# S5 mixer and mixture-of-experts layer: one weight matrix per load unit, and another closing order

## The chip, the core and the metric

The kernel runs on one NeuronCore of a Trainium2 chip. The metric is the device time of one execution in microseconds (us). The program is written instruction by instruction: every engine has its own stream, and the streams meet in semaphores. The engines are TensorE (PE in the rows, its weight loads PEld), VectorE (DVE), ScalarE (ACT), GpSimd (POOL) and SyncE (SP), which issues nearly all DMAs.

## What is computed

One layer for two groups of tokens, 128 context tokens and 256 latent tokens, with 1024 channels, in fp32: a bidirectional diagonal state-space mixer, then a mixture of experts. With the mixer and its scan left out, the second half is:

```python
h = rms_norm(x, norm_ffn) * (1 + sc2) + sh2
scores = sigmoid(h @ router_w)                 # 16 experts in 4 groups, 2 chosen
g = einsum("nd,edf->nef", t, w_gate)           # w_gate, w_up: (16, 1024, 1024)
u = einsum("nd,edf->nef", t, w_up)
a = silu(g) * u * combine[:, :, None]          # combine: the two weights of a token
y = einsum("nef,efd->nd", a, w_down)           # w_down: (16, 1024, 1024)
x = x + g2 * y
out = rms_norm(x, norm_final)
```

The three weight tensors of the experts are 192 MiB together and each byte is read once.

## The kernel before, in words

The first 320 us hold the mixer (adaLN weights, discretisation, scan, GLU) and the routing. Then come the experts, 0 to 15, in one loop of PE (line 1426) whose body holds two experts, an even and an odd one; eight rounds of it run. `expert` (L1355) does this for one expert:

- The tokens of the expert lie as `xgT`, 8 chunks of 128 channels by up to 96 tokens, in three tiles `t` of 32 tokens. If a register says that the expert has over 64 tokens, `third_gate_up` (L1344) first multiplies tile 2; otherwise a branch jumps over it.
- `gate_up` (L1322) multiplies tiles 0 and 1: for each chunk `k` four matmuls of 32 stationary columns, placed beside each other in the array, each over 512 moving columns (256 of gate and 256 of up). A fp32 matmul is two matmul instructions with a weight load each.
- `gather_x` (L1310) collects the next expert's tokens with one-hot matmuls; in between three pairs of transposes (L1380) turn the activations.
- `third_down` (L1349), also behind a branch, and `down` (L1329) multiply by the down weights, 256 moving columns per matmul.

ScalarE makes silu of the gate (L866) and VectorE the product with up (L1886). GpSimd scatters an expert's rows to `y2_d` in HBM (L597), and the last expert's rows stay on the chip.

Weights come in units of 1 MiB, 12 to an expert. Before, units 0 to 7 each hold chunk `k` of gate and of up, units 8 to 11 two chunks of down; each unit is two DMAs of 512 KB with rows of 4 KB. Units 0 to 5 have one buffer, 6 to 11 two (`unit_of`, L235). SP issues the loads in a fixed order (`load_unit` L442, `load_both` L471): of each expert units 6 to 11, then 0 to 5, each behind a wait for `unit_free`, which PE raises when it has used the unit up. PE waits for each unit's landing (`wait_unit`, L1338). For the last expert the order is the same, so the last bytes to arrive are those of units 0 to 5, chunks of gate and up. Behind all weights SP waits for the 15th scatter and loads `y2_d` back (`load_y2`, L486).

The close: ScalarE scales the first choice's rows (`first_choice`, L859), VectorE adds the second's, multiplies by the adaLN gate and adds the residual (`other_choice`, L1874; three operations of 1024 columns per token tile). PE spreads the last expert's rows over the tokens (L1450), and `combine` (L1936) multiplies each 256 columns of that by the gate and adds the sum made before. Then come the final norm (L1949) and the stores.

`modulate` (L1644) writes the normalised input `h2` of the router and the experts, on VectorE, in two halves of 512 columns per token tile.

Of the kernel before, what the change touches and what calls it, by code (L numbers as in the profile page):

```python
# [37 lines left out]
ALU = mybir.AluOpType  # L38
# [3 lines left out]
P = 128  # L42
D = 1024
KT = D // P
T_CTX, T_LAT = 128, 256
T = T_CTX + T_LAT
NT = T // P
# [10 lines left out]
NE, NGRP, EPG = 16, 4, 4  # L58
# [12 lines left out]
UNIT = 2048  # L71
NU = 12
SINGLE = 6
MAGIC = 12582912.0
LOG2E = 1.4426950408889634
LN2_HI, LN2_LO = 0.693359375, -2.12194440e-4
# [10 lines left out]
def build(nc, x_prompt, x_sample, c, state_re, state_im, c_ctx, norm_mix, norm_ffn, w_ada, b_ada,  # L87
# [7 lines left out]
    with ctx:  # L95
# [139 lines left out]
        def unit_of(u, odd):  # L235
            return odd_unit[(u - SINGLE - 1) % (NU - SINGLE)] if odd and u >= SINGLE else ring[:, u, :]
# [84 lines left out]
        def landed(u, odd):  # L321
            return ld_odd[u - SINGLE] if odd and u >= SINGLE else ld_unit[u]

# [12 lines left out]
        def _(sp):  # L336
# [83 lines left out]
            for t in range(1, NT):  # L420
                load_x_again(t, ld_xagain)
            load_mod(1, ld_mod2)
            sp.dma_start(rw, router_w.rearrange("(k p) e -> p k e", p=P)).then_inc(ld_route, 16)
# [18 lines left out]
            def load_unit(u, i, odd):  # L442
                def of_pair(w):
                    return w[0].rearrange("(i two) p n -> two i p n", two=2)[int(odd), bass.ds(i, 1)]
                for h in ((1, 0) if u == KT else (0, 1)):
                    if u < KT:
                        src = of_pair((w_gate, w_up)[h])[:, u * P:(u + 1) * P, :]
                    else:
                        k = 2 * (u - KT) + h
                        src = of_pair(w_down)[:, k * P:(k + 1) * P, :]  # L450
                    sp.dma_start(unit_of(u, odd)[:, h * D:(h + 1) * D], src.rearrange("a p n -> (a p) n")
                                 ).then_inc(landed(u, odd), 16)

            sp.wait_ge(pe_yT, 6)
            for u in (0, 1, 5):
# [13 lines left out]
            load_unit(6, 0, True)  # L469

            def load_both(before, i, odd):  # L471
                for u in range(SINGLE, NU):
                    sp.wait_ge(unit_free, before + (int(odd) * NU + u + 1 - 2 * NU))
                    load_unit(u, i, odd)
                for u in range(SINGLE):
                    sp.wait_ge(unit_free, before + (int(odd) * NU + u + 1 - NU))
                    load_unit(u, i, odd)
            for u in range(SINGLE):
                sp.wait_ge(unit_free, u + 1)
                load_unit(u, 0, True)  # L480
            with sp.Fori(1, NE // 2) as i:
                for odd in (False, True):
                    load_both(i * (2 * NU), i, odd)
            sp.wait_ge(y_sent, 16 * (NE - 1))

            def load_y2():  # L486
# [139 lines left out]
        def _(act):  # L626
# [236 lines left out]
            def expert(it, last=False):  # L863
                for t in range(TT):
                    act.wait_ge(unit_free, it * NU + KT)
                    act.activation(sg[:, t, :], ps[t][:, 0:256], ACT.Silu).then_inc(silu_done, 1)  # L866
                act.wait_ge(at_ps, it * TT + 2)
                act.activation(aT[:, 0:2, :, :], ps[7][:, :].rearrange("p (t c n) -> p t c n", t=2, c=2), ACT.Copy
                               ).then_inc(at_ev, 1)
                act.wait_ge(at_ps, it * TT + 3)  # L870
                act.activation(aT[:, 2, :, :], ps[4][:, 256:512].rearrange("p (c n) -> p c n", c=2), ACT.Copy
                               ).then_inc(at_ev, 1)
                if last:
                    for t in range(NT):
                        first_choice(t, 1)
                act.wait_ge(unit_free, it * NU + NU)
                act.wait_ge(y_free, it + 1)
                if last:
                    act.activation(y_last[:, 0:2, :], ps[3][:, :].rearrange("p (t n) -> p t n", t=2), ACT.Copy
                                   ).then_inc(act_y_last, 1)  # L880
                    act.activation(y_last[:, 2, :], ps[4][:, 0:256], ACT.Copy).then_inc(act_y_last, 1)
                else:
                    rows_of_slots()

# [35 lines left out]
        def _(pe):  # L920
# [398 lines left out]
                if end == KT:  # L1319
                    last.then_inc(xt_ps, 1)  # L1320

            def gate_up(k, t, odd):  # L1322
                w = unit_of(k, odd).rearrange("p (a n) -> p a n", a=2)
                for j in range(4):
                    last = pe.matmul(ps[t][32 * j:32 * j + 32, :], xgT[:, k, 32 * t:32 * t + 32],  # L1325
                                     w[:, :, 256 * j:256 * j + 256], start=(k == 0), stop=(k == KT - 1))
                return last

            def down(kk, t, odd):  # L1329
# [7 lines left out]

            def wait_unit(u, it, two, odd):  # L1338
                if u < SINGLE:
                    pe.wait_ge(ld_unit[u], it * 32 + 32)  # L1340
                else:
                    pe.wait_ge(landed(u, odd), two * 16 + 32)

            def third_gate_up(it, two, odd):  # L1344
                for k in range(KT):
                    wait_unit(k, it, two, odd)
                    gate_up(k, 2, odd)

            def third_down(it, two, odd):  # L1349
                for kk in range(KT):  # L1350
# [4 lines left out]
            def expert(it, two, e, odd, count=None):  # L1355
# [8 lines left out]
                for k in range(KT):  # L1364
                    wait_unit(k, it, two, odd)
                    gate_up(k, 0, odd)
                    gate_up(k, 1, odd).then_inc(unit_free, 1)
                if odd:
                    with pe.If(e < NE - 2):
                        gather_x(it + 1, 0, 5)  # L1370
# [2 lines left out]
                for t in range(TT):  # L1373
                    pe.wait_ge(prod_done, it * TT + (TT + t + 1))
                    if t == 2:
                        pe.wait_ge(y_ev, it * 12 + 12)
                    for c2 in range(2):
                        out = ps[7][:, 256 * t + P * c2:256 * t + P * c2 + P] if t < 2 else \
                            ps[4][:, 256 + P * c2:256 + P * c2 + P]
                        last = pe.transpose(out, act_a[:, t, c2 * P:(c2 + 1) * P], ident[:])  # L1380
                    last.then_inc(at_ps, 1)
                if odd:
                    with pe.If(e < NE - 2):
# [71 lines left out]
        def _(dve):  # L1455
# [181 lines left out]
            def v_part(d, r):  # L1637
# [3 lines left out]
                (negated if r else minus)(to).then_inc(dve_v, 1)  # L1641
                dve.wait_ge(dve_v, 2 * d + r + 1)

            def modulate(t, src, dst, rows4, done):  # L1644

                for b in range(2):
                    c2 = slice(512 * b, 512 * b + 512)
                    step(stt(dst[:, t, c2], src[:, t, c2], stat[:, 4 + t:5 + t], rows4[b], ALU.mult, ALU.mult))
                    tt(dst[:, t, c2], dst[:, t, c2], rows4[2 + b], ALU.add).then_inc(done, 1)
            columns(0)  # L1650
            w_rest(0)
            w_first(1)
# [221 lines left out]
            def other_choice(t, loads):  # L1874
                dve.wait_ge(act_mo, NT * (loads - 1) + t + 1)
                m = y2c[0][:, t, :]
                stt(m, y2c[1][:, t, :], cmb[:, 1, t:t + 1], m, ALU.mult, ALU.add).then_inc(dve_mix, 1)
                dve.wait_ge(dve_mix, 2 * (NT * (loads - 1) + t) + 1)
                tt(m, m, gate2[:, 1 if t else 0, :], ALU.mult).then_inc(dve_mix, 1)
                dve.wait_ge(dve_mix, 2 * (NT * (loads - 1) + t) + 2)  # L1880
                tt(m, m, x1[:, t, :], ALU.add).then_inc(dve_pre, 1)

            def expert(it, next_but_one, last_of_round=False, last=False):
                for t in range(TT):
                    dve.wait_ge(silu_done, it * TT + (t + 1))
                    tt(act_a[:, t, :], sg[:, t, :], ps[t][:, 256:512], ALU.mult).then_inc(prod_done, 1)  # L1886
                if not last_of_round:
                    evict_x(it + 1)
                if next_but_one is not None:
                    find_tokens(next_but_one)  # L1890
                if last:
                    dve.wait_ge(ld_gate, 64)
# [42 lines left out]

            def combine(t):  # L1936
                dve.wait_ge(pe_back, t + 1)
                for j in range(4):
# [14 lines left out]
            dve.wait_ge(dve_pre, NT)  # L1953
            combine(0)
            combine(1)
            mean_square(0)
# [32 lines left out]
```

## Time and profile before

| what | value |
|---|---|
| runs | 814.47, 815.2 and 821.3 us; median 815.2 |
| profiled execution, its own time as its page gives it (its span) | 817.2 us |
| PE matmul busy | 748.4 us, 92% |
| PE weight load busy | 412.8 us, 51% |
| VectorE, ScalarE, GpSimd busy | 305.3, 187.4 and 38.3 us |
| moved by DMA | 261.09 MB, 320 GB/s over the span |

A row of a window gives the stretch, its length, each engine's busy time with the number of its instructions in brackets, the granted clock of TensorE (1.00 is 2.4 GHz, 0.50 is 1.2 GHz), the busy share of the DMA engines, and GB/s. "issue" as a releaser means that the engine waited for nothing that the profile shows. A row of the DMA queues gives packets, MB, and share of the 16 engines; the kind "instruction" is the transfer of program code.

### The profile page before, as it was taken

The numbers are of one execution on the slowest core, as the hardware profiler recorded it, in microseconds if no ns is written. First come the engines' busy times: TensorE is split into PE (matmuls) and PEld (weight loads), VectorE is DVE, ScalarE is ACT, GpSimd is POOL, SyncE is SP. The second block draws the span as 40 slices with busy tenths as digits, with TensorE's granted clock in tenths as the row PEclk, the third lists the DMA queues.
The fourth block names the chain that finished last, engine by engine and source line by source line (L and its number), as shares of the span: only waits on it lengthen the run. The fifth ranks groups of instructions, "written<-read, shape, count | busy, mean of one in ns | idle before, by whom it ended". The sixth has DMA issues, their size and how long they took to land.

```text
span 817.2 us, 22876 instructions
## 1 busy us (share of the span) xinstructions
PE 748.4 (92%) x9776; PEld 412.8 (51%) x9777; DVE 305.3 (37%) x803; ACT 187.4 (23%) x394; POOL 38.3 (5%) x102
## 2 busy tenths in 40 slices
PE   6899877789999988989999999999999999998982
PEld 6454553474654466635653644644636544653431
DVE  6799669996022264111211111201111111211147
ACT  5534431200032133022111021201112021202123
POOL 2000000000010001100000000000000000000000
PEclk9999998957999977999999999999999999999997
DMA  8920469820149995999999999999999999999941
GB/s 328 392 91 2 186 245 384 340 91 23 35 157 348 331 374 193 404 409 407 411 410 410 409 411 410 410 410 410 411 410 406 411 410 410 410 410 410 403 180 79
DMA packets 73230, 261.09 MB, mean 320 GB/s; under 512 B 10668, under 2 KB 10716, under 8 KB 70104
## 3 DMA queue, kind: packets, MB, share of 16 engines
q1 hardware_dynamic: 71032, 257.17, 80.1%
q0 software_dynamic: 1552, 2.99, 1.0%
q8 instruction: 42, 0.69, 0.3%
q10 hardware_dynamic: 592, 0.14, 0.1%
q14 instruction: 12, 0.10, 0.0%
HBM read 252.49 MB, written 9.17 MB: 320 GB/s over the span
## 4 chain that ended last, share of the span: by engine, by line
PE 80%; DVE 10%; DMA 4%; issue 3%; ACT 2%; ACTq 1%; POOL 0%; SPq 0%; DVEq 0%; POOLq 0%
PE ps L1325 28%; PE ps L1332 14%; PE ps L1317 10%; PE ps L1231 7%; PE ps L1046 5%; DMA ring<-in_moe_w_up 4%; DVE sreg L1709 3%; PE ps L1291 3%; PE ps L1167 3%; DVE scan_t L1701 3%; PE ps L1104 2%; PE ps L1380 1%; PE ps L1404 1%; PE ps L1034 1%; PE ps L939 1%
## 5 line engine op out<-in xcount | busy, mean ns | idle before, releaser
L1325 PE MATMUL ps<-ring,vreg 128*32 128x512 f32 x1952 | 216.7, 597 | 11.3 <-DMA ring<-in_moe_w_up 4.9
L1325 PEld LDWEIGHTS ps<-ring,vreg 128*32 128x32 f32 x1952 | 63.2, 110 | 156.1 <-issue 143.6
L1886 DVE TENSOR_TENSOR vreg<-vreg,ps 128x256 f32<-128x256 f32 x48 | 17.3, 417 | 218.7 <-ACT vreg L866 218.7
L1317 PEld LDWEIGHTS ps<-vreg,sreg 128*128 128x128 f32 x720 | 82.7, 192 | 12.6 <-issue 12.6
L1317 PE MATMUL ps<-vreg,sreg 128*128 128x96 f32 x720 | 86.0, 276 | 0.0
L1904 DVE COPY vreg<-ps 32x256 f32<-32x256 f32 x90 | 38.1, 424 | 100.5 <-PE ps L1332 98.2
L889 ACT ACTIVATE vreg<-ps 32x256 f32<-32x256 f32 x90 | 33.6, 373 | 140.4 <-PE ps L1332 138.5
L1332 PE MATMUL ps<-ring,vreg 128*32 128x256 f32 x1088 | 61.0, 380 | 0.4 <-issue 0.4
L1231 PE MATMUL ps<-ring 128*128 128x512 f32 x128 | 59.0, 620 | 1.5 <-issue 0.7
L866 ACT ACTIVATE vreg<-ps 128x256 f32<-128x256 f32 x48 | 15.0, 385 | 194.9 <-PE ps L1325 194.9
L1709 DVE TENSOR_TENSOR sreg<-sreg,scan_t 128x128 f32<-128x128 f32 x190 | 46.6, 284 | 2.1
L1332 PEld LDWEIGHTS ps<-ring,vreg 128*32 128x32 f32 x1088 | 35.0, 110 | 23.3 <-issue 0.8
L1046 PE MATMUL ps<-ring,sreg 128*128 128x512 f32 x96 | 43.0, 599 | 1.4 <-DVE sreg L1623 1.4
L1231 PEld LDWEIGHTS ps<-ring 128*128 128x128 f32 x128 | 25.0, 199 | 31.9 <-issue 30.8
L1701 DVE TENSOR_TENSOR scan_t<-a,sreg 128x256 f32<-128x256 f32 x95 | 37.1, 416 | 1.1
L1871 DVE COPY vreg<-ps 128x480 f32<-128x480 f32 x16 | 10.5, 658 | 71.7 <-PE ps L1317 69.5
L1332 PE MATMUL ps<-sreg,vreg 128*32 128x256 f32 x576 | 33.1, 381 | 0.0
L1046 PEld LDWEIGHTS ps<-ring,sreg 128*128 128x128 f32 x96 | 17.7, 190 | 23.0 <-issue 22.5
L1167 PE MATMUL ps<-sreg,vreg 64*64 64x32 f32 (+1 forms) x1024 | 25.2, 265 | 3.5 <-issue 3.2
L1291 PE MATMUL ps<-ring 128*128 128x512 f32 x64 | 27.6, 592 | 0.0
L1167 PEld LDWEIGHTS ps<-sreg,vreg 64*64 64x64 f32 x1024 | 24.1, 180 | 5.7 <-issue 5.4
L1332 PEld LDWEIGHTS ps<-sreg,vreg 128*32 128x32 f32 x576 | 18.9, 111 | 12.7 <-issue 0.6
(312 smaller groups left out, 730.8 us busy)
## 6 DMA issues: line engine op xcount, KB each, us to landing
ring<-in_moe_w_gate SPq DMA_DIRECT2D x112, 512.0 KB, 13.0
ring<-in_moe_w_up SPq DMA_DIRECT2D x112, 512.0 KB, 14.2
ring<-in_moe_w_down SPq DMA_DIRECT2D x64, 512.0 KB, 11.1
ring<-in_w_ada SPq DMA_DIRECT2D x16, 1024.0 KB, 7.5
sreg<-in_moe_w_down SPq DMA_DIRECT2D x32, 512.0 KB, 12.0
ring<-in_w_ada SPq DMA_DIRECT2D x16, 512.0 KB, 11.9
ring<-in_ssm_w_glu SPq DMA_DIRECT2D x8, 1024.0 KB, 13.4
tmat<-in_moe_w_down SPq DMA_DIRECT2D x16, 512.0 KB
```

What stands on the lines that cost most here:

```text
L889: act.activation(yrow[32 * t:32 * t + 32, 256 * j:256 * j + 256], src, ACT.Copy).then_inc(y_ev, 1)
L1046: last = pe.matmul(ps[4 + m % 4][:, :], hT[:, k, (m // 2) * P:(m // 2 + 1) * P], win[:, k, (m % 2) * 512:(m % 2 + 1) * 512], start=(k == 0 ...
L1167: last = pe.matmul(y_out(bank_of(i), i, n, o, cols), v, states_of(a, d, r, g, first_col - 1 + 2 * d, cols), start=False, stop=(d == 1 and ...
L1231: last = pe.matmul(ps[GLU_BANK[m] + part][:, :], lhs, ring[:, GLU_SLOT[k], col:col + 512], start=(k == 4), stop=(k == 3))
L1291: last = pe.matmul(ps[GLU_BANK[m] + part][:, :], yT_lat[:, k, P:2 * P], ring[:, GLU_SLOT[k], col:col + 512], start=(k == 4), stop=(k == 3))
L1317: last = pe.matmul(bank[:, col * CAP:(col + 1) * CAP], h2[:, t, k * P:(k + 1) * P], onehot[:, t, :], start=(t == 0), stop=(t == NT - 1))
L1325: last = pe.matmul(ps[t][32 * j:32 * j + 32, :], xgT[:, k, 32 * t:32 * t + 32], w[:, :, 256 * j:256 * j + 256], start=(k == 0), stop=(k == ...
L1332: last = pe.matmul(ps[3 + t // 2][32 * dj:32 * dj + 32, 256 * (t % 2):256 * (t % 2) + 256], aT[:, t, c2, 32 * j:32 * j + 32], unit_of(KT + ...
L1701: step(tt(scan_t[:, st, :, :].rearrange("p x (d g) -> p x d g", d=2), A4, chunk_states(f[st] - 1, b[st] + 1, "xdg"), ALU.mult), False)
L1709: step(tt(to, to, tb, ALU.add), False)
L1886: tt(act_a[:, t, :], sg[:, t, :], ps[t][:, 256:512], ALU.mult).then_inc(prod_done, 1)
L1904: cp(yrow[32 * t:32 * t + 32, 256 * j:256 * j + 256], src).then_inc(y_ev, 1)
```

## The change

- Units 0 to 3 hold a quarter of gate each, 4 to 7 a quarter of up, 8 to 11 a quarter of down. A unit is one DMA of 1 MiB; each partition gets two neighbouring rows of the matrix, 8 KB in one piece.
- So chunk `2q + h` of the channels is rows `256q + 2p + h`. `modulate` writes `h2` in that order (through `prod`, with a wait behind each half), the router's weights are loaded in it, and the transposes of the activations read every second column.
- Gate and up have matmuls of their own, each over 256 columns instead of one over 512.
- Of each expert SP loads units in the order 6, 7, 9, 8, 10, 11, 0 to 5. The last expert has the order 6, 7, 0 to 5, 8 to 11.
- `other_choice` is one operation; the multiplication by the gate and the residual add are done in `combine`, behind the add of the last expert's rows. ScalarE scales the first choice after it has copied the last expert's rows out. The wait for the gate's load stands ahead of `combine`.

```diff
+LAST_ORDER = (6, 7, 0, 1, 2, 3, 4, 5, 8, 9, 10, 11)
+QU = 4
...
+            sp.dma_start(rw.rearrange("p (q h) e -> p q (h e)", h=2),
+                         router_w.rearrange("(q p h) e -> p q (h e)", p=P, h=2)).then_inc(ld_route, 16)
...
-                for h in ((1, 0) if u == KT else (0, 1)):
-                    if u < KT:
-                        src = of_pair((w_gate, w_up)[h])[:, u * P:(u + 1) * P, :]
-                    else:
-                        k = 2 * (u - KT) + h
-                        src = of_pair(w_down)[:, k * P:(k + 1) * P, :]
-                    sp.dma_start(unit_of(u, odd)[:, h * D:(h + 1) * D], src.rearrange("a p n -> (a p) n")
-                                 ).then_inc(landed(u, odd), 16)
+                which, q = divmod(u, QU)
+                src = of_pair((w_gate, w_up, w_down)[which])[:, q * 2 * P:(q + 1) * 2 * P, :]
+                sp.dma_start(unit_of(u, odd), src.rearrange("a (p h) n -> (a p) (h n)", h=2)
+                             ).then_inc(landed(u, odd), 16)
...
-                for u in range(SINGLE, NU):
-                    sp.wait_ge(unit_free, before + (int(odd) * NU + u + 1 - 2 * NU))
+                for u in (6, 7, 9, 8, 10, 11):
+                    if u != 8:
+                        sp.wait_ge(unit_free, before + (int(odd) * NU + u + 1 - 2 * NU))
...
+            load_both((NE - 2) * NU, NE // 2 - 1, False)
+            for u in LAST_ORDER:
+                sp.wait_ge(unit_free, (NE - 1) * NU + u + 1 - (NU if u < SINGLE else 2 * NU))
+                load_unit(u, NE // 2 - 1, True)
...
-            def gate_up(k, t, odd):
-                w = unit_of(k, odd).rearrange("p (a n) -> p a n", a=2)
+            def gate_up(u, h, t, odd):
+                part, q = divmod(u, QU)
                 for j in range(4):
-                    last = pe.matmul(ps[t][32 * j:32 * j + 32, :], xgT[:, k, 32 * t:32 * t + 32],
-                                     w[:, :, 256 * j:256 * j + 256], start=(k == 0), stop=(k == KT - 1))
+                    last = pe.matmul(ps[t][32 * j:32 * j + 32, 256 * part:256 * part + 256],
+                                     xgT[:, 2 * q + h, 32 * t:32 * t + 32],
+                                     unit_of(u, odd)[:, h * D + 256 * j:h * D + 256 * j + 256],
+                                     start=(u == 0 and h == 0), stop=(q == QU - 1 and h == 1), skip_group_check=True)
...
-                for k in range(KT):
-                    wait_unit(k, it, two, odd)
-                    gate_up(k, 0, odd)
-                    gate_up(k, 1, odd).then_inc(unit_free, 1)
+                for u in range(2 * QU):
+                    wait_unit(u, it, two, odd)
+                    for h in range(2):
+                        for t in range(2):
+                            last = gate_up(u, h, t, odd)
+                    last.then_inc(unit_free, 1)
...
-                        last = pe.transpose(out, act_a[:, t, c2 * P:(c2 + 1) * P], ident[:])
+                        last = pe.transpose(out, act_a[:, t, :].rearrange("p (n c) -> p c n", c=2)[:, c2], ident[:])
...
-                    step(stt(dst[:, t, c2], src[:, t, c2], stat[:, 4 + t:5 + t], rows4[b], ALU.mult, ALU.mult))
-                    tt(dst[:, t, c2], dst[:, t, c2], rows4[2 + b], ALU.add).then_inc(done, 1)
+                    step(stt(prod, src[:, t, c2], stat[:, 4 + t:5 + t], rows4[b], ALU.mult, ALU.mult))
+                    tt(dst[:, t, c2].rearrange("p (q h n) -> p q h n", q=2, h=2), by_unit_rows(prod),
+                       by_unit_rows(rows4[2 + b]), ALU.add).then_inc(done, 1)
+                    dve.wait_ge(done, 2 * t + b + 1)
...
-                stt(m, y2c[1][:, t, :], cmb[:, 1, t:t + 1], m, ALU.mult, ALU.add).then_inc(dve_mix, 1)
-                dve.wait_ge(dve_mix, 2 * (NT * (loads - 1) + t) + 1)
-                tt(m, m, gate2[:, 1 if t else 0, :], ALU.mult).then_inc(dve_mix, 1)
-                dve.wait_ge(dve_mix, 2 * (NT * (loads - 1) + t) + 2)
-                tt(m, m, x1[:, t, :], ALU.add).then_inc(dve_pre, 1)
+                stt(m, y2c[1][:, t, :], cmb[:, 1, t:t + 1], m, ALU.mult, ALU.add).then_inc(dve_pre, 1)
...
-                    step(tt(x1[:, t, c2], back_of(t, j), gate2[:, 1 if t else 0, c2], ALU.mult), j == 3)
+                    step(tt(m[:, c2], back_of(t, j), m[:, c2], ALU.add), j == 3)
                 if t == 0:
                     dve.sem_inc(dve_back, 1)
-                tt(x1[:, t, :], x1[:, t, :], y2c[0][:, t, :], ALU.add).then_inc(dve_x2, 1)
+                step(tt(m, m, gate2[:, 1 if t else 0, :], ALU.mult))
+                tt(x1[:, t, :], x1[:, t, :], m, ALU.add).then_inc(dve_x2, 1)
```

## Rows read from the trace of the kernel before

**Rows 1.** Head of the page.
```profile
span 817.2 us, 22876 instructions
```

**Rows 2.** Windows: all before the loop, loads with 8 KB rows, the loop's second round.
```profile
0.00:319.90 319.90, 278.96 (x4408) 172.60 (x4409) 204.46 (x579) 91.89 (x184) 9.79 (x35) 0.90 0.59 221
...
120.00:130.00 10.00, 3.97 (x136) 1.88 (x140) 10.00 (x42) 0.00 (x0) 0.00 (x0) 0.81 1.01 419
...
379.50:433.90 54.40, 54.14 (x620) 28.66 (x620) 9.81 (x25) 10.44 (x25) 2.91 (x8) 1.00 1.03 410
```

**Rows 3.** Chain that ended last, in order of time, first rounds of the loop.
```profile
319.98 13.94 PE ps L1325 x128
...
348.95 2.14 issue
351.10 14.78 PE ps L1325 x120
...
379.56 13.94 PE ps L1325 x128
...
399.66 7.04 PE ps L1332 x128
...
433.99 6.19 PE ps L1325 x53
```

**Rows 4.** The same chain at the end of the loop.
```profile
710.14 13.83 PE ps L1325 x128
...
733.22 15.28 DMA ring<-in_moe_w_up
...
779.79 5.40 PE ps L1325 x48
...
788.10 8.84 PE ps L1332 x128
...
797.84 2.17 issue
```

**Rows 5.** Groups of PE and DVE instructions by line and shape.
```profile
L1325 PE MATMUL ps<-ring,vreg 128*32 128x512 f32 x1952 | 216.7, 597 | 11.3 <-DMA ring<-in_moe_w_up 4.9 <-issue 4.9 <-DVE vreg L1872 1.4
...
L1332 PE MATMUL ps<-ring,vreg 128*32 128x256 f32 x1088 | 61.0, 380 | 0.4 <-issue 0.4
...
L1380 PE MATMUL ps<-ident,vreg 128*128 128x128 f32 x96 | 13.4, 274 | 1.0 <-DVE vreg L1886 1.0
...
L1649 DVE TENSOR_TENSOR sreg<-sreg 128x512 f32<-128x512 f32 x6 | 4.1, 691 | 0.2
```

**Rows 6.** DMA queue of program code, stretch 0 to 318, then 318 to 368.
```profile
q8 instruction: 34, 0.56, 0.7%
...
q8 instruction: 6, 0.10, 0.8%
```

**Rows 7.** DMA queues, stretch 368 to 796: the two largest (q8 has no row).
```profile
q1 hardware_dynamic: 46170, 168.08, 98.4%
q0 software_dynamic: 1216, 2.79, 1.7%
```

**Rows 8.** Timeline of PE before the loop: start, length, instructions [idle before them].
```profile
112.84 2.28 PE L1104 MATMUL ps<-ring 64*64 64x100 f32 x93 [0.67 <-issue]
...
123.38 0.52 PE L1128 MATMUL ps<-vreg,tmat 64*16 64x64 f32 x20 [3.42 <-issue]
...
129.85 0.62 PE L1134 MATMUL ps<-dskip,i 32*16 32x64 f32 x15 [2.65 <-issue]
...
162.93 0.85 PE L1153 MATMUL ps<-ring,tmat 64*64 64x64 f32 x42 [4.28 <-issue]
```

**Rows 9.** Timeline of the close: ScalarE, then VectorE.
```profile
787.67 3.22 ACT L861 ACTIVATE ring<-ring,cmb 128x1024 f32<-128x1024 f32 x3
...
798.95 1.23 DVE L1881 TENSOR_TENSOR ring<-ring,sreg 128x1024 f32<-128x1024 f32 x1
...
801.72 1.42 DVE L1940 TENSOR_TENSOR sreg<-ps,gate 128x256 f32<-128x256 f32 x4 [1.55 <-PE ps L1450]
```

More of the change, by code:

```diff
@@ L422, in _ @@
             load_mod(1, ld_mod2)
-            sp.dma_start(rw, router_w.rearrange("(k p) e -> p k e", p=P)).then_inc(ld_route, 16)
+            sp.dma_start(rw.rearrange("p (q h) e -> p q (h e)", h=2),
+                         router_w.rearrange("(q p h) e -> p q (h e)", p=P, h=2)).then_inc(ld_route, 16)
             sp.dma_start(rb, router_b.rearrange("(a e) -> a e", a=1).broadcast_to((P, NE))).then_inc(ld_route, 16)
@@ L480, in _ @@
                 load_unit(u, 0, True)
-            with sp.Fori(1, NE // 2) as i:
+            with sp.Fori(1, NE // 2 - 1) as i:
                 for odd in (False, True):
                     load_both(i * (2 * NU), i, odd)
+            load_both((NE - 2) * NU, NE // 2 - 1, False)
+            for u in LAST_ORDER:
+                sp.wait_ge(unit_free, (NE - 1) * NU + u + 1 - (NU if u < SINGLE else 2 * NU))
+                load_unit(u, NE // 2 - 1, True)
             sp.wait_ge(y_sent, 16 * (NE - 1))
@@ L872, in expert @@
                                ).then_inc(at_ev, 1)
-                if last:
-                    for t in range(NT):
-                        first_choice(t, 1)
                 act.wait_ge(unit_free, it * NU + NU)
@@ L881, in expert @@
                     act.activation(y_last[:, 2, :], ps[4][:, 0:256], ACT.Copy).then_inc(act_y_last, 1)
+                    for t in range(NT):
+                        first_choice(t, 1)
                 else:
@@ L1339, in wait_unit @@
                 if u < SINGLE:
-                    pe.wait_ge(ld_unit[u], it * 32 + 32)
+                    pe.wait_ge(ld_unit[u], it * 16 + 16)
                 else:
-                    pe.wait_ge(landed(u, odd), two * 16 + 32)
+                    pe.wait_ge(landed(u, odd), two * 8 + 16)
             def third_gate_up(it, two, odd):
-                for k in range(KT):
-                    wait_unit(k, it, two, odd)
-                    gate_up(k, 2, odd)
+                for u in range(2 * QU):
+                    wait_unit(u, it, two, odd)
+                    for h in range(2):
+                        gate_up(u, h, 2, odd)
             def third_down(it, two, odd):
@@ L1363, in expert @@
                         third_gate_up(it, two, odd)
-                for k in range(KT):
-                    wait_unit(k, it, two, odd)
-                    gate_up(k, 0, odd)
-                    gate_up(k, 1, odd).then_inc(unit_free, 1)
+                for u in range(2 * QU):
+                    wait_unit(u, it, two, odd)
+                    for h in range(2):
+                        for t in range(2):
+                            last = gate_up(u, h, t, odd)
+                    last.then_inc(unit_free, 1)
                 if odd:
@@ L1642, in v_part, with by_unit_rows @@
                 dve.wait_ge(dve_v, 2 * d + r + 1)
+            def by_unit_rows(a):
+                return a.rearrange("p (q n h) -> p q h n", q=2, h=2)
             def modulate(t, src, dst, rows4, done):
@@ L1891, in expert @@
                 if last:
-                    dve.wait_ge(ld_gate, 64)
                     for t in range(NT):
@@ L1937, in combine @@
                 dve.wait_ge(pe_back, t + 1)
+                m = y2c[0][:, t, :]
                 for j in range(4):
                     c2 = slice(256 * j, 256 * j + 256)
-                    step(tt(x1[:, t, c2], back_of(t, j), gate2[:, 1 if t else 0, c2], ALU.mult), j == 3)
+                    step(tt(m[:, c2], back_of(t, j), m[:, c2], ALU.add), j == 3)
                 if t == 0:
                     dve.sem_inc(dve_back, 1)
-                tt(x1[:, t, :], x1[:, t, :], y2c[0][:, t, :], ALU.add).then_inc(dve_x2, 1)
+                step(tt(m, m, gate2[:, 1 if t else 0, :], ALU.mult))
+                tt(x1[:, t, :], x1[:, t, :], m, ALU.add).then_inc(dve_x2, 1)
             def mean_square(t):
@@ L1953, in _ @@
             dve.wait_ge(dve_pre, NT)
+            dve.wait_ge(ld_gate, 64)
             combine(0)
```

## The prediction

> **What bounds the kernel now.** I read the head of the page first (span 817.2 us, [rows 1]), then the chain that ended last, then the windows of the stretches in it, then the queues of the DMAs, and last the timeline of the close. The chain runs through PE from 319.98, where the first expert begins, to the end of the last down product at 796.94. In the second round of the loop PE is busy 54.14 of 54.4 us [rows 2]: the experts are bound by PE's instructions. At the same time the DMA engines are full at 410 GB/s. An expert of two tiles takes PE 27.2 us (54.43 for the pair from 379.56 to 433.99, [rows 3]), and its 12.58 MB take 30.7 us at that rate. So PE lives on what was loaded ahead, and at the end of the loop this is used up: there the chain goes over to weight loads (733.22 on, [rows 4]), and the last gate and up wait for the last bytes. Behind 796.94 come 20 us of close, set by VectorE from 801.72 on [rows 9].
>
> What decides here, I think, is in the queue of program code. Up to 318 us it moved 34 packets, 0.56 MB, so 16.5 KB each [rows 6], and PE ran 4408 matmul instructions and 4409 weight loads [rows 2]: 259 instructions to a packet. In the first rounds of the loop 6 more packets came, and from 368 to 796 none: the queue has no row there [rows 7]. The loop was fetched once and then stayed on the chip.
>
> **Change, part 1: the loop's code grows.** A round of two two-tile experts runs 620 + 620 instructions [rows 2]. Jumped over are, per expert, tile 2 of gate and up (8 chunks x 4 matmuls x 2 instructions, with as many weight loads: 128) and tile 2 of down (128). The body is 1240 + 2 x 256 = 1752 instructions, 6.8 packets. Gate and up now take two matmuls where one stood, 128 instructions more for each of three tiles, 768 more in a round. The body becomes 2520, or 9.7 packets. No row shows a loop of this size. The rows show that 7 packets, 115 KB, stay; 128 KB is the next round size, and 9.7 packets (160 KB) are over it. A body that overruns its store from front to back loses each packet before it comes round again, so I take it that all of it is fetched anew in each of the eight rounds.
>
> What a fetch costs is seen before the loop. During loads with 8 KB rows (120 to 130, 419 GB/s, [rows 2]) PE stood still 3.42, 2.65 and, a little later, 4.28 us with nothing to wait for; with the queues idle, 0.67 [rows 8]. Two of these standstills end at 123.38 and 129.85, one packet apart: 6.5 us from packet to packet while loads fill the queues. Code with 256 columns per matmul runs 128 matmuls and 128 loads, one packet, in 7.04 us [rows 3], so it hides the next fetch just about. Jumped code hides nothing. In a two-tile expert the jump over tile 2 of gate and up was half a packet and is now 256 instructions, a whole one. In the first round the shorter jump of the second expert was followed by a stop of 2.14 us at 348.95 [rows 3]. The jump over tile 2 of down is half a packet, 3.2 us, but it comes behind the gather and its transposes, whose 108 instructions run 6.2 us (393.50 to 399.66, [rows 3]) against 2.7 us for fetching them; I take nothing for it.
>
> So the jump costs between 0.67 (queues idle) and 6.5 us (nothing hidden). I take the middle, 3.6, since the row nearest to it, 2.14, is for half the jump. Behind such a stop the matmuls are slow for a while: 120 of them took 14.78 us at 351.10, where at 13.94 for 128 they take 13.07 [rows 3], so 1.7 more. That is 5.3 us for each of 13 experts (three of 16 run their third tile and don't jump; the first of these starts at 433.99): 69. The first round has already paid 59.58 - 54.43 = 5.15 [rows 3]; 64 is left. The seven jumps back to the loop's start now go to code that is gone: from nothing to 2.17 each (the stop behind the jump out of the loop, 797.84, [rows 4]); with half of it, 8. Sum of part 1: +72. Its bounds: 7 x 5.15 = 36 if a round costs what the first cost, and 13 x 8.2 - 5 + 15 = 117.
>
> The Trainium skill ("Runtime: NRT & Kernel Launch", Instruction fetch mechanics) says two things that point different ways. It gives PE an instruction memory of 128 KiB, filled in order in blocks of 16 KiB, by which this loop would not stay. It also calls the cost of crossing a block mostly hidden, which by itself would make the time that of rival 1. The standstills of 2.65 to 4.28 us under full queues speak against the second.
>
> **Part 2: the matmuls themselves.** A tile's gate and up were 64 matmul instructions of 512 columns, 13.94/2 = 6.97 us; they are now 128 of 256 columns, which take 7.04 at the rate of down [rows 3]: +0.07, and +2.5 for the 35 tiles (16 x 2 + 3). Bounds: -1 (a contiguous row instead of two pieces) and +5.
>
> **Part 3: loads and the end of the loop.** One DMA instead of two per unit halves SP's issues, and rows of 8 KB move at 419 instead of 410 GB/s [rows 2]. In the middle this gains nothing, as PE is the bound. At the end it matters: from 710.14 to 796.94 the last three experts take 86.8 us [rows 4]; without waits they take 2 x 27.2, then 13.94 for the last gate and up, 2.9 from there to down (785.19 to 788.10) and 8.84: 80.1. That is -6.7, whether by faster loads, by the new order of the last expert (down behind gate and up on SP's queue, with only the read-back of `y2_d` behind it) or because a slower PE lets the loads run ahead. If part 1 holds, it is the last of these, and the new order gains nothing of its own. The read-back waits for the 15th scatter, as before. Unit 9 ahead of 8 costs at most one load, 2.5 us at 419 GB/s, and only where PE is at the loads' heels; 0.
>
> **Part 4: the close.** Per token tile `combine` has one more operation of 1024 columns, 1.23 us [rows 9], on the path: +3.7. Two of the three operations of `other_choice` go, but they ended ahead of PE's rows anyway (1.55 us idle before 801.72). In exchange ScalarE's scaling (3.22) now starts when it has copied the last rows, 0.9 us behind down; VectorE's last add of 1.28 ends about 5.4 behind down, while `combine` began 4.8 behind it: +0.6. Sum +4.3; were the order kept, 0. The wait for the gate's load is long met.
>
> **Part 5: small edits.** The modulating add reads every second column: 0.69 us each [rows 5], two of six on the way to the routing; between 0 and +1.4, I take 0, as the element count stays. Its new wait holds only VectorE's next half, some hundredths. The transposes (13.4 us in all, [rows 5]) read every second column: 0 to +13, I take 0; no row parts such a read from a plain one. The router's weights come long before their use.
>
> **Sum.** 817.2 + 72 + 2.5 - 6.7 + 4.3 = 889.3 us for the profiled execution. The median of the runs is 2.0 below its time: 887. With the bounds of part 1 the forecast's own range is 851 to 932.
>
> **Rivals.**
> 1. The loop stays on the chip, or its fetches hide behind 7-us packets. For it: no row shows a loop that didn't stay, and 7.04 is over 6.5. Against it: the stops in [rows 8]. Then 817.2 + 2.5 - 6.7 + 4.3 - 2.0 = 815.3: no change, as the close gives back what the last experts gain. If the wider rows also brought no speed, the last gate and up would still wait: up to 822.
> 2. The other side: the code stays and the loads, 3% faster, keep ahead of PE to the end. Then the idle time before gate and up goes, DMA and issue (of 11.3 us, [rows 5], 4.9 as "issue" beside the 6.7 above), the last down runs at the 7.04 of others instead of 8.84, matmuls of 256 columns cost nothing, and only the 3.7 of the close is paid: 817.2 - 6.7 - 4.9 - 1.8 + 3.7 - 2.0 = 805.5. It decides from where the code fits; for it speaks that the loads are full and late at 733.22, against it that the stops of 4.9 are mostly such as the first round's.
> 3. Every packet stops PE, as 8 KB rows hold the queues longer: 72 more packets at 3.4 us, or two thirds of them once the loads have gaps: about 1000.
>
> **Chances.** Forecast 0.67, rival 1 0.20, rival 2 0.08, rival 3 0.05. The first rests on counts and on stops seen in three places; what is open is the store's size. Under 1% this kernel's measurement can't tell a change from none. Faster by over 1%: 0.08 (rival 2); within 1%: 0.20 (rival 1); slower: 0.72. The range of 811 to 932 takes in rival 1 and leaves out rivals 2 and 3 and the forecast's own tails.
>
> **What would show it.** In the new profile: code packets all through the loop, some 70 more than the 6 of [rows 6]; "issue" stops of PE behind the jumps, and a clock under 1.00 in the steady stretch; two-tile experts of 31 to 36 us instead of 27.2; DMA busy share under 1 there; no wait for `w_up` at the end; two 1.23-us operations behind each of the last adds. If the code queue shows no packet in the loop, part 1 is wrong and the time is that of rivals 1 or 2.

## The result and the profile after

The changed kernel takes 941.8 us (median, 939.3 to 943.7), the kernel before 814.9 beside it: a ratio of 1.150, 95% interval 1.146 to 1.155. It is slower by 127 us, where 72 + 2.5 - 6.7 + 4.3 had been forecast, and it lies above the range. Some executions of these kernels fall into a slower state, and the medians and ratios below are of the others. The profiled execution has a span of 940.8 us, 123.6 more than [rows 1].

The program code's queue is read first, as the prediction rests on it. In the windows 0 to 318, 318 to 368 and 368 to 796, as in [rows 6, 7] (packets, MB, share of 16 engines):

```profile
q8 instruction: 34, 0.56, 0.7%
...
q8 instruction: 7, 0.11, 0.9%
...
q8 instruction: 61, 1.00, 0.9%
```

Where the kernel before had no row, 61 packets came; one round, from 465.9 to 543.4, has 11 of them. The 9.7 forecast left out waits and branches, and packets that the loop touches in part. The chain through the loop, beside [rows 3]:

```profile
382.98 7.04 PE ps L1337 x128
390.02 4.86 issue
394.88 1.08 PE ps L1328 x6
395.96 4.54 issue
400.50 16.59 PE ps L1328 x250
...
430.37 0.63 PE ps L1328 x8
431.00 5.10 issue
436.10 15.47 PE ps L1328 x248
...
464.85 0.49 issue
465.33 0.63 PE ps L1328 x7
465.96 3.89 issue
469.85 22.35 PE ps L1328 x377
```

The first expert of a round stops twice, once behind the branch back to the loop's start (390.02) and once six matmul instructions later (395.96); the second stops once (431.00). So the first takes 40.4 us (390.02 to 430.37) and the second 34.5, against 27.2 before. Between 318 and 916 us the chain has 20 such stops, of 89.5 us in all: 7 that come first behind the branch back (31.9 us) and 13 behind the jump over tile 2 of gate and up (57.6 us). A stop does not stand at the branch itself: 8 matmuls run behind the jump of the second expert (430.37), and 7 behind the branch back where a three-tile expert follows and nothing is jumped over (465.33). There the code at the branch's target was at hand, and the code behind it was not. In a two-tile round both branches lie ahead of the first stop (390.02), so which of the two it belongs to can't be read there. Behind each stop the matmuls are slow. Windows of the stop at 395.96 and of what follows (seventh figure: granted clock, then the share of the DMA engines and GB/s):

```profile
396.00:400.50 4.50, 0.00 (x0) 0.00 (x0) 0.00 (x0) 0.00 (x0) 0.00 (x0) 0.50 0.67 262
400.50:404.00 3.50, 3.50 (x36) 2.05 (x39) 0.00 (x0) 0.00 (x0) 0.36 (x2) 0.50 0.02 5
404.00:408.00 4.00, 4.00 (x64) 2.55 (x60) 0.00 (x0) 0.00 (x0) 0.00 (x0) 0.77 0.72 242
408.00:412.00 4.00, 4.00 (x82) 2.67 (x77) 0.00 (x0) 0.00 (x0) 0.00 (x0) 1.00 1.02 383
```

TensorE idles, the clock is granted at 0.50 (1.2 GHz), stays there for 3.5 us of work and is at 1.00 (2.4 GHz) from 408 on. On the chain, 4419 gate and up matmuls (all but the 61 that ran ahead of their expert's first stop) took 277.8 us; at the rate of an expert that never stopped (384 in 20.72) they take 238.4, so 39.4 us are lost behind the stops, where the windows show the lower clock.

The loop runs from 322.56 to 915.24, so it is 592.7 us long against 477.0 (319.98 to 796.94): +115.7. The loop starts 2.6 later. The rest lies behind the last down (beside [rows 4, 9]):

```profile
908.08 7.16 PE ps L1337 x128
916.14 2.02 issue
918.17 2.98 PE ps L1458 x24
921.27 1.43 DVE ring L1949 x4
922.83 1.24 DVE ring L1952
924.09 1.22 DVE sreg L1953
...
936.09 1.28 DVE ring L1962
```

Each tile's sum has two operations behind it in place of one, and the close takes 25.6 us in place of 20.3: +5.3. No gate or up waits for `w_up` any more.

### The profile page after: what moved, and what is told of

Same layout as the page of the kernel before. It is cut to its first block, busy times and chain, and to the rows that moved or that the text cites. A ratio compares the mean times of both kernels' runs of the same rounds, so it can differ in the third digit from the quotient of the medians.

```text
span 940.8 us, 26868 instructions
## 1 busy us (share of the span) xinstructions
PE 788.8 (84%) x12016; PEld 507.2 (54%) x12017; DVE 301.9 (32%) x800; ACT 187.4 (20%) x394; POOL 38.3 (4%) x102
## 4 chain that ended last, share of the span: by engine, by line
PE 77%; issue 11%; DVE 9%; ACT 2%; DMA 1%; SPq 0%; DVEq 0%; ACTq 0%
PE ps L1328 30%; PE ps L1337 13%; PE ps L1320 9%; PE ps L1234 6%; PE ps L1049 5%; DVE sreg L1722 3%; PE ps L1294 3%; PE ps L1170 3%; DVE scan_t L1714 2%; PE ps L1107 1%; PE ps L1388 1%; PE ps L1412 1%; PE ps L975 1%; PE ps L1037 1%; PE ps L942 1%
## 5 line engine op out<-in xcount | busy, mean ns | idle before, releaser
L1328 PE MATMUL ps<-ring,vreg 128*32 128x256 f32 x3904 | 252.5, 418 | 91.6 <-issue 90.0
L1328 PEld LDWEIGHTS ps<-ring,vreg 128*32 128x32 f32 x3904 | 145.4, 120 | 197.8 <-issue 135.1
L1337 PE MATMUL ps<-ring,vreg 128*32 128x256 f32 x1088 | 60.4, 380 | 0.0
L1337 PEld LDWEIGHTS ps<-ring,vreg 128*32 128x32 f32 x1088 | 34.5, 110 | 22.7
L589 POOL TENSOR_TENSOR pool_tick<-ident 1x1 f32<-1x1 f32 x30 | 5.5, 183 | 502.1 <-DVE vreg L1912 418.7
## 6 DMA issues: line engine op xcount, KB each, us to landing
ring<-in_ssm_w_glu SPq DMA_DIRECT2D x8, 1024.0 KB, 13.4
```

What stands on the lines that cost most here:

```text
L1328: last = pe.matmul(ps[t][32 * j:32 * j + 32, 256 * part:256 * part + 256], xgT[:, 2 * q + h, 32 * t:32 * t + 32], unit_of(u, odd)[:, h * D ...
L1337: last = pe.matmul(ps[3 + t // 2][32 * dj:32 * dj + 32, 256 * (t % 2):256 * (t % 2) + 256], aT[:, t, c2, 32 * j:32 * j + 32], unit_of(KT + ...
```

## Experiments

Two theories stood against each other. A: the loop's code has outgrown what stays on the chip, so that it is fetched anew in each round. B and C: something else in the change makes the stops, the 8 KB rows (B) or what is executed, more and smaller matmuls (C). Ratios go against the kernel before on the same chip, whose median there was 815 to 823 us.

**fit_512: the change with its matmuls 512 columns wide again.** Units are renumbered (unit 2q gate, unit 2q + 1 up), so that both lie side by side:

```diff
-                which, q = divmod(u, QU)
+                which, q = (u % 2, u // 2) if u < KT else (2, u - KT)
...
-                    last = pe.matmul(ps[t][32 * j:32 * j + 32, 256 * part:256 * part + 256],
-                                     xgT[:, 2 * q + h, 32 * t:32 * t + 32],
-                                     unit_of(u, odd)[:, h * D + 256 * j:h * D + 256 * j + 256],
...
+                w = pair_of(q, odd)
+                for j in range(4):
+                    last = pe.matmul(ps[t][32 * j:32 * j + 32, :], xgT[:, 2 * q + h, 32 * t:32 * t + 32],
+                                     w[:, :, h * D + 256 * j:h * D + 256 * j + 256],
```

> The changed kernel with one thing given back: units numbered so that a gate matrix and an up matrix of the same rows lie next to each other, so that one matmul takes 512 columns from both again. 8 KB rows, order of the last loads and closing stay. Theory A (the loop's code outgrew what stays on chip): the body is back at 1752 TensorE instructions, no instruction packets of TensorE in the loop (82 in the changed kernel), no issue stop of 2 us or more but the first one; time 814.9 - 6.7 (no DMA wait at the end) + 5.3 (close) = 813.5 us, 808 to 818. Rival B (the 8 KB rows, through their transfers, make the stops): issue stops stay at some 20, time 925 to 945.

819.6 us beside 818.8; ratio 1.0007 (0.996 to 1.0053). The code queue is back at 42 packets. The loop lasts 472.1 us (320.40 to 792.46), 4.9 less than before, and 25.5 us follow it, 5.3 more. 8 KB rows don't make the stops, and what the new loads gain, the new close takes.

**split_only: the kernel before with gate and up in two matmuls each.**

```diff
-                for j in range(4):
-                    last = pe.matmul(ps[t][32 * j:32 * j + 32, :], xgT[:, k, 32 * t:32 * t + 32],
-                                     w[:, :, 256 * j:256 * j + 256], start=(k == 0), stop=(k == KT - 1))
+                for a in range(2):
+                    for j in range(4):
+                        last = pe.matmul(ps[t][32 * j:32 * j + 32, 256 * a:256 * a + 256],
+                                         xgT[:, k, 32 * t:32 * t + 32], w[:, a, 256 * j:256 * j + 256],
...
```

> The kernel before with one thing changed: gate and up of a unit in two matmuls of 256 columns in place of one of 512; rows of 4 KB, load order, closing as before. Theory A: body of 2520 instructions, stops as in the changed kernel, 814.9 + 115.7 = 931 us, 915 to 940. Variant A2 (packets are slow because they queue behind 8 KB rows): the same number of stops, each clearly shorter than 4.5 us, 870 to 905. Rival B (8 KB rows alone): 35 executions-worth of 0.07 us = 817 us, no stops.

934.4 us, ratio 1.138 (1.131 to 1.145). 123 code packets, and stops of the same pattern (4.87 and 4.03 in one round's first expert, 5.36 in its second). This one edit is nearly the whole loss, and rows of 4 KB hold the packets up as long as rows of 8 KB.

**dead_768, dead_32, dead_128: the kernel before with code that never runs.** B is out, C is not: more matmuls are also more executed. Here the executed matmuls are those of before.

```diff
                     with pe.If(count > 64):
                         third_gate_up(it, two, odd)
+                        with pe.If(count > 383):
+                            for _ in range(3):
+                                third_gate_up(it, two, odd)
```

> The kernel before with 768 TensorE instructions more in the loop's code that are never executed: three more third-tile gate and up blocks inside each of the two branches that two-tile experts skip, behind a count above 383 that no expert has. Matmuls executed, their widths, loads and closing stay; the jumps are as many (one more in the three-tile expert alone) but longer. Theory A (the extent of the code decides): instruction packets in the loop, 13 to 20 stops of 2 us or more, 870 to 930 us. Rival C (what is executed decides: more and smaller matmuls): no stops, 814 to 818 us.

970.0 us, ratio 1.183 (1.177 to 1.189), 123 packets, 21 stops of 2 us or more, 99.3 us in all: theory A, and over the 870 to 930 us that I expected of it, probably because the longer jumps pass a whole packet. C is out. The two smaller ones put k = 2 and 8 blocks of `gate_up` into the first expert's branch alone:

> The kernel before with two gate and up blocks (32 TensorE instructions and a branch) more in the code that two-tile even experts skip, never executed. By where the stops lie in the changed kernel the loop begins about 24 instructions ahead of a packet's end, so that the loop of before touches 8 packets, the last with some 60 instructions to spare. Theory A with room for 8 packets: still 8, no packets in the loop, 815 to 819 us. Rival (room is for less than 8, and before only just escapes by another count): stops, over 860 us.

> The same with eight gate and up blocks (128 instructions and a branch): 1880 in the loop, which touch 9 packets. Theory A with room for 8 packets: everything is fetched anew each round, 12 to 20 stops of 2 us or more, 870 to 940 us: a cliff, not a slope. Rival (the cost grows with what does not fit: one packet in nine): one stop of 4 to 5 us per round, 840 to 860 us.

901.2 and 907.5 us beside 818.9 (one run each). The time of dead_128 came as expected (with 10 stops of 2 us or more in the loop, where 12 to 20 had been expected); dead_32 did not. In its chain a jump right behind the branch back costs two fetches in a row:

```profile
376.07 10.11 issue
386.18 16.68 PE ps L1325 x128
...
416.06 1.81 issue
...
445.01 5.97 issue
450.98 1.93 PE ps L1325 x7
452.91 2.42 issue
```

From 368 to 796 there were 53 packets, and one round (521.8 to 597.7) has nine. So 32 instructions that never run cost 82 us. My count of the room left (60) was wrong: with waits and branches, the compiled loop of before has 1805 instructions, not 1752, and counted in packets of 256 from the program's start it reaches from 34.80 to 41.84; with dead_32 to 41.98. That would still be eight packets, but nine were fetched, so the packets begin earlier than this count has it. The stops give an estimate of how much: in no_jump, below, TensorE passes 10 matmuls behind the branch back before it stops, where the count has 24 up to the packet's end, so 14 matmuls with their loads, 28 instructions, too many. By that the loop of before ends at 41.95, inside its eighth packet, and that of dead_32 at 42.09, in a ninth. The loop lay within 34 instructions of a cliff.

**dead_32_shift: the same 32 instructions, the loop moved.** 36 transposes more stand ahead of the loop:

```diff
             pe.wait_ge(dve_oh_last, 1)
+            for _ in range(36):
+                pe.transpose(ps[3][0:CAP, 0:P], oh_last[:, 0, :], ident[:])
             for t in range(NT):
```

> The kernel with 32 instructions never executed, and 36 transposes more ahead of the loop (each done again at once by those that were there), which push the loop's first instruction some 70 instructions on, out of the last tenth of its packet. The loop has 1839 instructions as in the run that took 901 us. Theory G (what counts is how many packets of 256 the loop touches, and there is room for 8): it touches 8 again, no packets in the loop, and the time is that of before with some 4 us of transposes: 819 to 825 us. Rival (the number of instructions counts, or the branch in it): 12 stops as before the shift, 895 to 910 us.

819.6 us beside 817.0 (one run each). Queues from 368 to 796, and the window of the same stretch:

```profile
q1 hardware_dynamic: 46180, 168.12, 98.4%
...
q8 instruction: 1, 0.02, 0.0%
```

```profile
368.00:796.00 428.00, 414.75 (x4780) 209.87 (x4776) 75.94 (x173) 76.51 (x170) 20.34 (x55) 1.00 1.00 399
```

The reader is to see one packet in place of 53, and a clock of 1.00. Nothing was taken out of the loop; it only begins in another place. What counts is the number of packets that the loop touches: eight stay, nine are all fetched again.

**no_jump: the changed kernel with tile 2 computed for every expert** (both experts called without `n`, so the two branches and the load of the counts go).

> The changed kernel with the third tile computed for every expert, so that no branch in the loop is taken but the one back to its start. The 13 two-tile experts get 6.9 + 3.5 us of matmuls more each (gate and up 20.7 against 13.8, down 10.50 against 7.04): +135 us of work. Theory E (a packet is fetched while the one before it runs, and only a jump makes TensorE wait): stops at the way back alone, one or two per round, 7 to 14 in all, none in odd experts: 15 to 50 us of stops less, 1000 to 1045 us. Rival (each packet of the loop stops TensorE, 8 to 10 per round): 60 stops or more, over 1150 us.

986.1 us (one run). The loop is still fetched in each round, 11 packets from 480.5 to 561.7, yet:

```profile
398.75 0.84 PE ps L1328 x10
399.59 4.01 issue
403.60 21.93 PE ps L1328 x374
...
431.75 10.50 PE ps L1337 x192
442.25 20.72 PE ps L1328 x384
...
469.20 10.50 PE ps L1337 x192
479.69 0.84 PE ps L1328 x10
480.54 4.04 issue
```

One stop per round, seven in all, of 25.7 us; the other ten packets of a round are hidden. 135 us more of work cost 44 us more of time, and the run lies below the 1000 to 1045 us expected: the stops shrank by 63.8 us, where 15 to 50 had been expected. Theory E holds: packets that are run through in order stop nothing here, and the stops come behind taken branches alone.

**thin_stream: the changed kernel with 128 of 2048 columns of each unit loaded from the third expert on (expert 2)**, so that the weight stream is gone and the experts compute with old columns.

```diff
-                sp.dma_start(unit_of(u, odd), src.rearrange("a (p h) n -> (a p) (h n)", h=2)
+                sp.dma_start(unit_of(u, odd)[:, 0:n], src.rearrange("a (p h) n -> (a p) (h n)", h=2)[:, 0:n]
```

> The changed kernel with the weights of experts 3 to 16 loaded in part alone: 128 of the 2048 columns of each unit, the same number of issues, so that the stream of 8 KB rows is gone from the loop (the experts compute with old columns; the time is of matmuls, waits and packets alone). Code, jumps and packets stay. Theory F (a packet takes long because it stands behind the weight stream in the queues): the same 20 stops, each 1 to 3 us in place of 4.5, 880 to 910 us. Rival (a packet's way takes 4 to 5 us whatever else moves): 930 to 945 us.

885.9 us (one run); 123 packets and 20 stops as in the changed kernel, of 46.6 us in place of 89.5. Chain and window:

```profile
422.25 2.28 issue
424.53 13.59 PE ps L1328 x248
...
522.57 2.58 issue
525.78 2.90 issue
528.68 15.88 PE ps L1328 x250
```

```profile
368.00:860.00 492.00, 446.94 (x6958) 299.37 (x6946) 70.89 (x170) 76.22 (x175) 20.34 (x55) 0.96 0.12 36
```

A stop has two halves: some 2.3 us that remain with the queues near idle (36 GB/s), and 2.1 us more that come with the weight stream. Behind the single short stop of 422.25 the matmuls are not slow either: 248 in 13.59 us, 13.4 at the full rate, and the granted clock is 1.00 from the stop to 432. In the changed kernel, behind the 5.10 us of 431.00, it is 0.50 for the first 3.5 us of work; and here too, behind the two stops from 522.57 on, it is 0.50 (528.7 to 532.0), and 250 matmuls take 15.88.

**close_only: the kernel before with the changed close.** The edits to `other_choice`, `combine` and ScalarE's order of the change, nothing else.

> The kernel before with the changed closing alone: down's rows added to the other choice first, gate and residual behind it. By the prediction +4.3 us, by the two traces of before and after +5.3: 819 to 820.5 us. Rival D (the two more operations per tile are hidden, and the longer close of the changed kernel came from the slow clock of its TensorE at the end): 815 to 816 us.

823.2 us beside 818.8, ratio 1.0068 (1.0031 to 1.0104), so +2.5 to +8.5 us: slower, as predicted; the size is within the interval. In the trace 24.9 us follow the last down in place of 20.3, +4.7, and two operations of 1.24 and 1.22 us stand behind each tile's adds, so rival D is out; the last down itself took 7.16 us in place of 8.84, of which more is said in the last section.

**fit_old_close and fit_rows: of the change, what might be worth keeping.** fit_old_close is fit_512 with the close of before; fit_rows also takes the load order of before for the last expert.

> fit_512 with the closing of the kernel before: of the change, the 8 KB rows and the order of the last loads stay, units paired for 512 columns. Theory: no packet in the loop, no DMA wait for the last experts (-6.7 us by the chain of before) and no +4.7 to +5.3 us in the close: 808 us beside a kernel before at 815, a ratio of 0.990 to 0.994. Rival (the weight stream, not the order, sets the end, and what is saved at the last loads is lost at the start): ratio 0.998 to 1.002.

> fit_old_close with the load order of before for the last expert too, so that of the change the 8 KB rows alone stay. Theory H (the order of the last loads removed the DMA waits): in the chain the two last experts wait for up or down rows again, 4 to 7 us in all, 812 to 819 us. Rival (rows of 8 KB, which move 420 GB/s against 410, arrive early enough by themselves): no wait of over 1 us for a load in the last experts, 808 to 814 us.

fit_old_close: 818.5 us beside 818.9, ratio 0.9971 (0.9933 to 1.001), between the two expectations and not resolved. fit_rows (one run): 818.1 beside 817.0. Time that TensorE waits for `w_up` in the window 700 to 800, in before and in fit_rows:

```profile
PE ps L1325 <- DMA ring<-in_moe_w_up: 4.9, 7, 1.2
```

```profile
PE ps L1330 <- DMA ring<-in_moe_w_up: 1.6, 1, 1.6
```

In fit_512 the row is gone. Neither expectation of fit_rows held for the waits: by these traces 8 KB rows, with the units that come with them (421 GB/s in the loop's second round against 410 in [rows 2]), took 3.3 of the 4.9 us, the order the last 1.6.

**fit_shift: a version that beats both.** fit_old_close, with the loop pushed into a fresh packet by transposes that run where TensorE waits for VectorE:

```diff
+            for _ in range(16):
+                pe.transpose(ps[3][:, 0:P], ident[:], ident[:])
             transpose_h2(2)
...
+            for _ in range(14):
+                pe.transpose(ps[3][:, 0:P], ident[:], ident[:])
             pe.wait_ge(oh_early, 1)
```

> fit_old_close with 30 transposes more in two places ahead of the loop where TensorE waits for VectorE (14 ahead of the first gather, 16 ahead of the third tile's transposes), which push the loop's start 60 instructions on, into a fresh packet as in the shifted run. Theory G: still 8 packets, and the stops of the first round (0.78, 1.05 and 2.73 us in fit_old_close; none in the shifted run) are gone; with the 4.9 us that the loop of fit_512 has already saved at the last loads, a ratio of 0.989 to 0.995. Rival (the first stops only move, or the transposes cost at the start what is saved): ratio 0.996 to 1.001.

811.2 us beside 823.0, ratio 0.986 (0.982 to 0.991), a little better than expected. The stop of 2.73 us in the first round is gone; 1.03 of another is left. From the start of the first expert to the end of the last down it takes 468.9 us against 477.0:

```profile
320.40:789.30 468.90, 462.54 (x5296) 250.19 (x5296) 85.08 (x197) 89.49 (x198) 28.52 (x67) 1.00 0.97 402
```

Neither edit is seen to gain by itself: fit_old_close, with the rows alone, was not resolved from before, and in dead_32_shift, which has a shift and rows of 4 KB, TensorE came to the weights early and waited longer for them (4.9 in before); in fit_shift this row is gone. The shift with rows of 4 KB and without the dead code was not run. Waits of TensorE in the loop of dead_32_shift:

```profile
PE ps L1325 <- DMA ring<-in_moe_w_up: 8.7, 11, 1.5
PE ps L1325 <- issue: 2.5, 7, 0.4
```

So the 8 KB rows together with the shift are worth 1.4% here, while the loop stays within eight packets.

## Why the prediction was wrong

**Part 1, the mechanism, was right; its size was not.** The code did outgrow its place, and 61 packets came where [rows 7] had none. The sum gave +72, the loop shows +115.7. Three terms carry the difference:

- *The jump back.* Seven at half of 2.17 were to cost 8 us; they cost 31.9, 4.6 each (25.7 in no_jump, 3.7 each, where no other branch is taken). This is the step that failed worst. The 2.17 came from 797.84 [rows 4], where the last weights had landed. It is the price with no stream beside it, as thin_stream's 2.3 shows, and halving it had no ground. That the jump over tile 2 stands right behind it, so that two fetches come in a row (4.86 and 4.54), was not seen.
- *The jump over tile 2.* 13 at 3.6 are 46.8; they cost 57.6, 4.4 each. The bounds were right (0.67 to 6.5), the middle was not: [rows 8] were read as "full queues", but the row picked as the nearest, 2.14, was half a jump in the first round.
- *The slow matmuls.* 13 x 1.7 = 22 was taken from one short stop; the chain has 39.4. 250 matmuls took 16.59 us behind the two stops at 390.02 and 395.96, and 248 took 15.47 behind the one at 431.00, against 13.5 and 13.4 at the full rate.

That is 24 + 11 + 17 = 52 us too little. The loop was 115.7 - (72 + 2.5 - 6.7) = 47.9 longer than forecast; the 4 us between are part 2, the last down and the transposes, below. Part 1 by itself came to 31.9 + 57.6 + 39.4 less the 5.15 that the first round of before had paid, 123.8, over its bound of 117. The bound gave room to the jump over tile 2 alone (6.5 each, which held). The way back stood in it at 15, with 2.17 as its most, and the slow matmuls at the same 22 as in the sum.

The Trainium skill ("Runtime: NRT & Kernel Launch", Instruction fetch mechanics) calls the crossing of a block mostly hidden, and warns that a taken branch to code which is not at hand stops the engine until it is fetched. I weighed only the first of these. The runs bear out both: ten of eleven packets hidden in no_jump, and stops of mostly 4 to 5 us behind the branches in the changed kernel. Its 128 KiB for PE are the eight packets of 16 KB that stay.

**Part 2.** 256 columns were to cost +2.5. Nothing of that shows: three tiles took 20.72 us against 20.60 to 20.81 in 512 columns, two tiles at that rate 13.8 against 13.8 to 13.94, so between -1 and 0 in all, near the lower bound.

**Part 3.** -6.7 for the last loads: the waits of 4.9 us that the trace of before shows are gone in fit_512, which has the loads and not the slow code. The other 1.8 us lay in the matmuls between those waits: gate and up of the last two experts took 16.4 and 18.2 us from first to last in before, 13.94 and 14.05 in fit_512. In the changed kernel itself the wait would have gone in any case, as predicted, for TensorE came late.

**Part 4.** +4.3 forecast, +5.3 behind the last down. The added operations are 3.7; `combine` begins 6.0 us behind down instead of 4.8, as `other_choice` ends 5.6 behind it and the spreading of the last rows ahead of the first add took 2.98 us at a granted clock of 0.51 (918.17), against 1.61 in before at 1.00. The slow spreading was not in the sum. The last down, though, takes 7.16 in place of 8.84, which was not foreseen here (rival 2 had it).

**Part 5.** The modulating add costs nothing (0.692 us against 0.691, [rows 5]); the transposes cost +1.2 (14.6 against 13.4), as bounded. The loop's start came 2.6 later; it lay between 319.0 and 324.1 in these runs, so nothing is made of that.

**Rivals.** Rivals 1 and 2 fell with the packets. The price of rival 1 is what fit_512 shows: no change, as the close gives back what the loads gain. Rival 3 fell with no_jump: packets in order stop nothing.

## What to carry to other kernels

Count the instructions of a loop body, skipped branches included, before doubling its matmuls: the loop of before sat within 34 instructions of where eight packets no longer hold it, and 32 instructions over that edge cost 82 us and 128 cost 89. Where a loop can't be kept small, the branches taken in it are what stops the engine (25.7 us of stops without the jumps, 89.5 with them); where it is just too long, move its start. And take a stall's price from a row in the same state of the queues: 2.2 us with the weights landed was 4.6 with them in flight.

## What the hardware showed beside this

- A loop's place matters beside its length. The loop of before stopped in its first round (2.14 us, [rows 3]); dead_32_shift, though longer, shows no idle time of "issue" above 0.4 us in its whole loop.
- The last down, the same 128 matmuls, ran at a granted clock of 0.81 in some runs and at 1.00 in others, a difference of 1.7 us. Windows of before and of close_only:

```profile
788.10:797.00 8.90, 8.80 (x128) 4.76 (x128) 7.93 (x7) 2.83 (x4) 0.00 (x0) 0.81 0.00 0
```

```profile
787.10:794.30 7.20, 7.11 (x128) 4.03 (x128) 0.00 (x0) 0.02 (x1) 0.00 (x0) 1.00 0.00 0
```

  Here VectorE's 7.93 us are what differs, but other runs part the two. In split_only VectorE was busy 6.21 us beside the last down and ScalarE 2.83, and the clock was 1.00 (7.16 us). In thin_stream both stood idle, and it was 0.82 (8.71 us). So the neighbours' work does not decide it, and the cause stays open.
